# Giving back a modulation chunk's slot of weights with its last product

## The diff under test

The last product of a chunk raises `slot_taken` itself, and the first product of the turn no longer does. ScalarE's copy waits on `slot_taken` with the chunk's count, and the semaphore `mod_row_filled` goes. The turn, the copy, the PSUM banks and both buffers of `mod_row` stay as they are; so does the order of all instructions on every engine. SyncE has one semaphore fewer to clear in each layer.

```
         slot_taken = [lsem(f"slot{s}_taken") for s in range(SLOTS)]
         hi_ready, parts_used = lsem("hi_ready"), lsem("parts_used")
-        mod_row_filled, mod_row_ready, modb_filled, modb_ready = (
-            lsem(n) for n in ("mod_row_filled", "mod_row_ready", "modb_filled", "modb_ready"))
+        mod_row_ready, modb_filled, modb_ready = (lsem(n) for n in ("mod_row_ready", "modb_filled", "modb_ready"))
...
                 def mod_rows(c, bank):
-                    eng.wait_ge(mod_row_filled, c + 1)
+                    eng.wait_ge(slot_taken[(C_MODB + c) % SLOTS], (C_MODB + c) // SLOTS + 1)
                     do(eng.activation(mod_row[:, c % 2, :], ps[:, bank, 0:3 * P], ACT.Copy), mod_row_ready)
...
                     mm = mod_part(matmul, w, bank, k0, k1)
                     if k1 == KD:
-                        mm.then_inc(mod_row_filled, 1)
+                        mm.then_inc(slot_taken[(C_MODB + c) % SLOTS], 1)
...
                     for m in range(3):
                         mm = matmul(ps[:, bank, col + 2 * m:col + 2 * m + 2], mod_row[:, c % 2, m * P:(m + 1) * P],
                                     c_("sel", 2), start=True, stop=True)
-                        if m == 0:
-                            mm.then_inc(slot_taken[(C_MODB + c) % SLOTS], 1)
                     return mm
```

## The program it belongs to

```
mod = jnp.dot(jax.nn.silu(cvec), P['mod_w'][l]) + P['mod_b'][l]
sh1, sc1, gt1, sh2, sc2, gt2 = jnp.split(mod[:, None, :], 6, axis=-1)
h = rms_norm(x, P['norm1_g'][l]) * (1 + sc1) + sh1
z = jnp.dot(h, P['w_in'][l])
...
merged = (g_a * jnp.dot(o_attn, P['proj_attn'][l])
          + g_s * jnp.dot(o_sgu, P['proj_sgu'][l])
          + g_r * jnp.dot(o_rwkv, P['proj_rwkv'][l]))
x = x + gt1 * jnp.dot(merged, P['w_out'][l])
h2 = rms_norm(x, P['norm2_g'][l]) * (1 + sc2) + sh2
x = x + gt2 * moe(h2, P, l)
```

## The kernel as it stood

| | us |
|---|---|
| median of three runs | 2676.57 |
| lowest and highest run | 2674.57, 2688.27 |
| the profiled execution's own time | 2685.56 |
| its span in the trace | 2683.5 |
| TensorE busy with products | 2254.8 (84% of the span) |
| VectorE busy | 1162.3 (43%) |
| ScalarE busy | 694.2 (26%) |
| mean granted TensorE clock | 0.904 of full speed |

### Profiler output for the unedited kernel

The page is one execution under the profiler, slowest core; times in us unless marked ns, Lnnn a source line. Parts: engine busy times, 40 slices in busy tenths (PEclk is TensorE's granted clock), DMA queues, the critical chain, the costliest instruction groups (busy, mean ns, idle before and its releaser), DMA issues.

```text
span 2683.5 us, 48355 instructions
## 1 busy us (share of the span) xinstructions
PE 2254.8 (84%) x19922; PEld 1679.7 (63%) x19922; DVE 1162.3 (43%) x1905; ACT 694.2 (26%) x1216; POOL 351.1 (13%) x389
## 2 busy tenths in 40 slices
PE   3999668887998879999549994888889987999993
PEld 1895457776787745555239852777767876555551
DVE  1457725544533622222353674455543336222224
ACT  1223423431212312222123242343222223122120
POOL 0000012120000032322100000222200002232220
PEclk9898869988999899999859986799889998999996
DMA  6333330000323379999632342100002342889886
GB/s 262 118 117 145 118 119 3 6 2 2 118 89 146 141 306 351 333 350 354 248 133 99 122 186 107 60 7 2 2 25 94 141 174 108 333 337 354 324 336 254
DMA packets 69265, 437.81 MB, mean 163 GB/s; under 512 B 23856, under 2 KB 26800, under 8 KB 37424
## 3 DMA queue, kind: packets, MB, share of 16 engines
q1 hardware_dynamic: 37504, 381.88, 36.8%
q0 software_dynamic: 28800, 37.83, 4.3%
q10 hardware_dynamic: 2736, 14.94, 1.3%
HBM read 545.96 MB, written 57.93 MB: 225 GB/s over the span
## 4 chain that ended last, share of the span: by engine, by line
PE 63%; DMA 15%; DVE 14%; issue 4%; ACT 3%; POOL 1%; SPq 0%; ACTq 0%; DVEq 0%; POOLq 0%
PE ps L1380 45%; DMA y_rows<-arena,mat 10%; PE ps L1956 8%; PE ps L1979 5%; DMA slot<-weights 2%; PE ps L1943 2%; DMA arena<-y_rows 1%; DMA h_room<-weights 1%; DVE W_lo L430 1%; DVE arena L1096 1%; DVE arena L1182 1%; DMA branches<-weights 1%; DVE arena L1080 1%; DVE arena L1336 1%; DVE arena L1001 1%
## 5 line engine op out<-in xcount | busy, mean ns | idle before, releaser
L1380 PE MATMUL ps<-arena 64*64 64x64 f32 (+5 forms) x8704 | 479.3, 249 | 92.9 <-POOL arena L531 20.4
L1380 PEld LDWEIGHTS ps<-arena 64*64 64x64 f32 (+3 forms) x8704 | 410.5, 152 | 155.5 <-issue 52.8
L1380 PE MATMUL ps<-H_hi,W_lo 128*128 128x384 f32 x768 | 270.9, 353 | 35.3 <-DVE H_lo L900 28.8
L1956 PE MATMUL ps<-arena 128*64 128x256 f32 x1408 | 268.1, 389 | 19.3 <-ACT arena L817 17.0
L1380 PE MATMUL ps<-H_lo,W_hi 128*128 128x384 f32 x768 | 264.0, 344 | 0.0
L1380 PE MATMUL ps<-H_hi,W_hi 128*128 128x384 f32 x768 | 263.9, 344 | 0.0
L424 ACT ACTIVATE W_hi<-slot 128x3072 fp32r<-128x3072 f32 x44 | 121.8, 2769 | 388.9 <-DMA slot<-weights 172.5
L531 POOL TENSOR_TENSOR arena<-arena,con 128x256 f32<-128x256 f32 x144 | 108.8, 756 | 838.4 <-ACT arena L721 577.3
L1956 PEld LDWEIGHTS ps<-arena 128*64 128x64 f32 x1408 | 155.3, 139 | 97.4 <-ACT arena L817 19.3
L430 DVE TENSOR_TENSOR W_lo<-slot,W_hi 128x3072 fp32r<-128x3072 f32 x44 | 147.8, 3358 | 146.1 <-ACT W_hi L424 145.7
L1313 DVE COPY arena<-ps 128x512 f32<-128x512 f32 x100 | 69.2, 692 | 269.1 <-DMA y_rows<-arena,mat 209.8
(11 more groups left out here) (273 smaller groups left out, 3630.5 us busy)
## 6 DMA issues: line engine op xcount, KB each, us to landing
slot<-weights SPq DMA_DIRECT2D x130, 1536.0 KB, 6.7
arena<-weights SPq DMA_DIRECT2D x92, 1536.0 KB, 10.5
h_room<-weights ACTq DMA_DIRECT2D x48, 1536.0 KB
branches<-weights ACTq DMA_DIRECT2D x24, 1536.0 KB
arena<-y_rows SPq DMA_DIRECT2D x8, 1536.0 KB, 18.1
slot<-y_rows SPq DMA_DIRECT2D x4, 1536.0 KB, 8.1
mat<-params SPq DMA_DIRECT2D x3, 1664.0 KB, 16.2
h_room<-weights SPq DMA_DIRECT2D x2, 1536.0 KB, 25.8
```

The lines of the kernel that those rows point to most:

```text
L1380: mm = eng.matmul(*args, **kw)
L1956: mm = eng.matmul(ps[o, 2 + i % 2, 0:256], XT[:, i % 2, k, o], w[h][0][:, k * 256:(k + 1) * 256], start=(k == 0), stop=(k == KD - 1))
```

## Measured

The kernel now needs 1.5% less time.

The changed kernel takes 2639.38 us (median of four runs, 2635.63 to 2642.43) where the kernel before takes 2679.86 us (median of four, 2674.57 to 2688.27). The ratio is 0.9845, with a 95% interval of 0.9814 to 0.9876: 1.5% faster, about 41 us. A second set of runs of both kernels gave 0.986 (0.9827 to 0.9892). The forecast was 45.3 us and 2631 us, in a range of 2608 to 2652 us. The 2679.86 us are the three runs of before and one more.

The account below looks back on a forecast made before the run. Bound: TensorE, with two slots but one transfer in flight ahead of the scans. Savings of 22.0 us (layer 1), 20.5 us (layer 2) and 2.8 us (clock) make 45.3 us: 2676.57 to 2631.3 us, range 2608 to 2652 us.

Parts of the forecast that it names:

- Where the gain lies: Ahead of each layer's scans: hidden transfers for chunks 12 and 13, 42.5 us over both layers; earlier fills in attention, zero.
- The lay-out of the stretch: Turn 10's start to scan 0's first product, instruction by instruction: 20.43 us instead of 42.42 and 40.98 us.
- the landing of chunk 15's fill: Ahead of the scans: issued at 8.55 us from turn 10's start, landed at 14.95 us, hidden from TensorE.
- The bound from the pair of fills: Ahead of the scans, with landings after 7.4 and 9.7 us: scan at 23.7 us, 35.9 us saved in all.
- an earlier upper clock: In the scans' start: upper clock some 4 us earlier, 1.4 us per layer, 2.8 us in all.
- The rival that had the upper clock inside the stretch: Ahead of the scans and in them: clock rises early and holds, 66 us saved, 2610 us; chance 0.18.
- 16 us into gapless work: Ahead of the scans and into them: upper clock returns about 16 us after gapless work begins, 6.5 us into the scan.
- 0.35 us per us: In the scans: each us at low clock costs 0.35 us, from 13.2 us more low clock for 4.66 us.
- the clock took nothing back: Rival in the scans: a lower clock loses 4.7 us or twice that, 2636 to 2641 us; 0.13 together with slower transfers.
- transfers slow one another: Rival ahead of the scans: pair's landing times, 38.7 us saved, 2638 or 2642 us; 0.13 together with clock taking part back.

## Afterwards

### Why the prediction was right

**Where the gain lies.** Right: four waits of 23.1 us in layer 1 (22.8 us in layer 2) became two of 4.7 us in each, chunks 12 and 13 wait no longer, the kernel with the turn right behind its chunk gets part of the same gain with the old release, and early releases in attention alone give 0.9997.

**The lay-out of the stretch.** From turn 10's start, forecast and measured in layer 1 (from 323.35): chunk 12 at 1.33 and 1.38; chunk 13 at 5.38 and 5.46; turn 12 at 8.10 and 8.18; chunk 14 at 11.0 and 10.91; chunk 15 at 15.05 and 16.98; scan at 20.43 and 22.35. All is within 0.1 us up to chunk 14, and one term is mis-sized: the landing of chunk 15's fill, taken as a lone one's 6.4 us, was 8.4 us. That is 1.9 us per layer, 3.9 us in all: 38.7 us measured where the sum had 42.5. It also made a second wait per layer (2.96 us) where the prediction had one. The bound from the pair of fills had 35.9 us, so the truth lay between the two bounds, and I had taken the upper one.

My reason for it had a misreading in it. I took the mean share of the DMA engines, 4.3 us per transfer, for the time in which a transfer moves data. Before the change a lone fill, issued at 326.18 and landed at 332.8, reads so, microsecond by microsecond (the last two columns are the DMA share and GB/s):

```profile
327.00:328.00 1.00, 0.00 (x0) 0.00 (x0) 0.97 (x2) 0.00 (x0) 0.00 (x0) 0.50 0.71 147
328.00:329.00 1.00, 0.00 (x0) 0.00 (x0) 0.96 (x2) 0.00 (x0) 0.00 (x0) 0.50 0.76 319
329.00:330.00 1.00, 0.00 (x0) 0.00 (x0) 0.97 (x2) 0.00 (x0) 0.00 (x0) 0.50 1.04 442
330.00:331.00 1.00, 0.00 (x0) 0.00 (x0) 0.97 (x2) 0.00 (x0) 0.00 (x0) 0.50 0.94 393
331.00:332.00 1.00, 0.00 (x0) 0.00 (x0) 0.93 (x3) 0.00 (x0) 0.00 (x0) 0.50 0.61 258
332.00:333.00 1.00, 0.14 (x4) 0.14 (x8) 0.93 (x3) 0.00 (x0) 0.00 (x0) 0.50 0.03 12
```

It moves data from about 1 us behind its issue to less than 1 us ahead of its landing, over some 5 us, at a rate that rises and falls. So a fill issued 4.05 us later meets its tail. But this overlap is small too, and the bytes alone don't explain a delay of 2 us.

**The clock.** Mis-sized too. I counted gapless work from chunk 14 on and gave 2.8 us for an earlier upper clock. The wait of 2.96 us ahead of chunk 15 put the same idle time in the same place before the scan, and the first 57 us of layer 1's scans took 57.15 us at a clock of 0.91, as before to the digit. The rival that had the upper clock inside the stretch came true in part, at no gain. Stretches of the changed kernel, granted clock in the third column from the end:

```profile
333.00:335.00 2.00, 0.74 (x12) 0.36 (x16) 0.00 (x0) 0.00 (x0) 0.00 (x0) 1.00 0.68 215
335.00:337.00 2.00, 2.00 (x17) 1.14 (x10) 0.00 (x0) 0.49 (x1) 0.00 (x0) 0.60 0.95 350
337.00:339.00 2.00, 0.37 (x2) 0.29 (x2) 0.00 (x0) 0.00 (x0) 0.00 (x0) 0.50 0.99 326
```

The clock was at its upper level at 333 to 335 us, and chunk 14 took 1.74 us instead of 2.79. But chunk 15's transfer had started when chunk 13 ended, so a faster chunk 14 only waited longer for it. The clock fell again while chunk 14's products still ran (the second row: 2.00 us busy, clock 0.60), behind the wait of 1.70 us and ahead of the one of 2.96 us; what took it down these rows don't say. By the Trainium skill, TensorE: Matmul & The Clock Gate, "What's actually happening", activity releases the throttle; the row agrees for this moment, which 8.6 us of products without a gap from 323.35 preceded. It doesn't hold each time: the profile of the changed kernel that has 507.8 us for the experts shows the same products without a gap from 322.37 to 331.98 in layer 1, and the clock stayed at 0.50. That profile also shows what the rise was worth:

```profile
322.37:344.75 22.38, 19.14 (x100) 10.42 (x100) 8.03 (x9) 2.43 (x5) 0.00 (x0) 0.50 0.63 225
```

TensorE was busy for 19.14 us instead of 17.69, chunk 15 waited 1.85 us instead of 2.96, and the stretch took 22.38 us against 22.35. The transfers decide it, and the rise was worth nothing. Nor were the "16 us into gapless work" of the prediction a fixed time: they fit only the rise in scan 0, at 355.9 us, 15.5 us behind chunk 15's start.

**The later scans.** Layer 2's scans were 6.6 us shorter on average of four profiles each. In the first 250 us of them the granted clock was 0.90, 0.90, 0.93 and 0.90 before and 0.94, 0.91, 0.94 and 0.95 after. Twice 250 us times the difference of the means (0.935 - 0.9075) is 13.8 us less at the lower clock, and at the forecast's 0.35 us per us 4.8 us of the 6.6. Layer 1 shows no such difference (0.93, 0.90, 0.95, 0.94 and 0.93, 0.95, 0.93, 0.92), and the kernel with early releases in attention alone, which has the long piece, had 0.93 in layer 2. So the clock took nothing back; whether it gave anything for the change isn't shown.

**The sum.** 38.7 us in the pieces, against 42.5 forecast for them and 45.3 with the clock; the medians differ by 40.5 us and the mean spans of four profiles by 42.2. The forecast was some 5 us too good of the gain and 8 us in the time; the other 3 us are the kernel before, whose median is 2679.86 us with the fourth run and was 2676.57 with three. The rival "transfers slow one another" had the right mechanism in its delayed second transfer. That its sum is 38.7 us too is luck: it is made of 35.9 us for the pieces, too little, and 2.8 us for an earlier clock in the scans, which didn't come. The measured 2639.38 us lie at the very edge of the band that the prediction gave its own lay-out (2622 to 2640 us); the gain came as laid out but for one landing time, and that landing was the rival's. VectorE waited 14.2 us for the last turn where I had 12, the 2 us by which the stretch is longer than laid out, and no other wait took the place of the one removed.

### What to carry over

Look for a release that stands, in its engine's order, behind an instruction that itself waits for a transfer: it makes two buffers work as one, and the trace shows it as waits of one length in strict alternation with work. Give the buffer back by the last instruction that reads it; where another engine waits for the same instruction, it can wait on that same semaphore, as here. Lay the new order out instruction by instruction with the trace's durations; it held to 0.1 us here, up to the one duration that the trace didn't have, a transfer issued 4 us behind another. And don't take a mean share for a length: 4.3 us of mean DMA share were a transfer that moves data for some 5 us.

### What the runs showed of the hardware

A transfer of 1.5 MB that is issued when the one before has landed lands 6.0 to 6.8 us after its issue in most cases. One issued 1.2 to 1.3 us behind another lands after 8.6 to 9.7 us, which the bytes go far to explain: at some 430 GB/s, about what the fullest rows show (442 and 393), two such transfers take 7.3 us (2 x 1.57 MB), a lone one's first data come about 1 us behind its issue, and the second landed 9.9 to 11.0 us after the first was issued. One issued 4.1 us behind another lands after 8.2 to 9.4 us in each of twelve cases (two layers of six profiles), and this the bytes don't explain: the first has only 2.1 to 2.5 us to go, and both together take 12.3 to 13.5 us. At gaps of 4.2 to 6.6 us anything from 6.2 to 9.3 us occurs. The view of stretches of the kernel with the merge's fill held back shows the second one's data phase:

```profile
332.00:333.00 1.00, 0.13 (x4) 0.13 (x8) 0.00 (x0) 0.00 (x0) 0.00 (x0) 1.00 0.47 111
333.00:334.00 1.00, 1.00 (x16) 0.29 (x12) 0.00 (x0) 0.00 (x0) 0.00 (x0) 1.00 0.77 283
334.00:335.00 1.00, 1.00 (x14) 0.70 (x6) 0.00 (x0) 0.49 (x1) 0.00 (x0) 1.00 0.99 381
335.00:336.00 1.00, 0.13 (x2) 0.04 (x1) 0.00 (x0) 0.00 (x0) 0.00 (x0) 1.00 0.98 393
336.00:337.00 1.00, 0.00 (x0) 0.00 (x0) 0.00 (x0) 0.00 (x0) 0.00 (x0) 1.00 0.68 270
337.00:338.00 1.00, 0.00 (x0) 0.00 (x0) 0.00 (x0) 0.00 (x0) 0.00 (x0) 0.84 0.32 135
338.00:339.00 1.00, 0.00 (x0) 0.00 (x0) 0.00 (x0) 0.00 (x0) 0.00 (x0) 0.50 0.03 12
```

It was issued at 330.8 and is slower than the lone fill above at both ends. Its first full microsecond here carries 111 GB/s at most, since the first transfer's last bytes are in it, and its last three 270, 135 and 12 GB/s, with nothing beside it, where the lone one ends with 258 and 12; as if some of the 16 DMA engines were behind the others. That is a reading of these rows, not a shown cause; neither the merge's fill nor being second in itself makes it.
